# Ranked experts: the slot list's zero fill first, two weight pieces asked for in the routing, and the combine inside the experts' block

### What is the reference?

```python
def moe_swiglu(h, router_w, router_b, w1, w3, w2):
    logits = (h @ router_w) + router_b
    top_logit, top_idx = lax.top_k(logits, TOP_K)
    top_p = jax.nn.softmax(top_logit, axis=-1)
    ...
    for e in range(N_EXPERTS):
        y = y + gates[..., e:e + 1] * swiglu(h, w1[e], w3[e], w2[e])
    return y
...
x = layer_norm(DN_ALPHA * x + gt2 * channel_mixer(x * (1.0 + sc2) + sh2), ln_g[i, 1], ln_b[i, 1])
```

### Which lines change?

In the routing SP issues the zero fill before it waits for the ranks, and then asks for two weight pieces rather than six. The other four are the first that SP asks for in the experts' block. The combine's parts become methods of a class and run at the end of the experts' block; the scaling of x by DN_ALPHA goes to DVE's start in it. POOL waits there for the stores that ACT reports.

```diff
             @block.sync
             def _(sp):
+                sp.wait_ge(k.v_for_p.sem, k.v_for_p.at(1))
+                sp.dma_start(slots_d.rearrange("(p b) a -> p (b a)", p=r.zeros[0]), zero[:, :]).then_inc(k.loaded[4].sem, 16)
                 if ranked:
                     sp.wait_ge(r.ranked, 1)
                     r.after_ranks(sp)
-                sp.wait_ge(k.v_for_p.sem, k.v_for_p.at(1))
-                sp.dma_start(slots_d.rearrange("(p b) a -> p (b a)", p=r.zeros[0]), zero[:, :]).then_inc(k.loaded[4].sem, 16)
                 sp.wait_ge(k.loaded[4].sem, k.loaded[4].at(16))
...
+class Combine:
...
+    def gather(self, pool):
+        k, r = self.k, self.r
+        for q in range(NT):
+            pool.wait_ge(k.prod_v.sem, k.prod_v.at(q - 1))
+            for j in range(2):
+                pool.indirect_dma_start(
+                    out=self.yg[:, q % 2, j, :], out_offset=None, in_=r.out_d,
+                    in_offset=bass.IndirectOffsetOnAxis(ap=r.dest[:, 2 * q + j:2 * q + j + 1], axis=0)
+                ).then_inc(k.gathered[q % 2].sem, 16)
...
+    def scale_x(self, dve):
+        if self.alpha != 1.0:
+            dve.tensor_scalar(self.k.x[:, :, :], self.k.x[:, :, :], self.alpha, None, ALU.mult)
+            dve.drain()
...
-    HB = 64
+    HB, EARLY = 64, 2
...
         def after_ranks(sp):
-            for n in range(RING_M):
+            for n in range(EARLY):
                 load_piece(sp, n)
...
+            joined = Combine(k, r, k.mod[:, 1, 5 * KC:6 * KC, 0], DN_ALPHA, blocks)
...
-                    for n in range(RING_M, PIECES * E):
+                    for n in range(EARLY, PIECES * E):
                         load_piece(sp, n)
...
                     overflow_pairs(pool, r, body)
+                    pool.wait_ge(main_stored, 1)
+                    pool.wait_ge(over_stored, Signal.HEAD + 32 * OVER)
+                    joined.gather(pool)
...
                     overflow_pairs(pe, r, body)
+                    joined.turn(pe)
...
                         act.wait_ge(y_stored[a], 16 * BIG[E])
+
+                    act.sem_inc(main_stored, 1)
...
                     for n in range(3):
                         x_rounds(0, n)
+                    joined.scale_x(dve)
...
                     overflow_pairs(dve, r, body)
-
-        combine(k, r, k.mod[:, 1, 5 * KC:6 * KC, 0], DN_ALPHA)
+                    joined.add(dve)
+
+            joined.close()
```

More of the change, by code:

```diff
@@ L2270, in route @@
             k.stored[j].base += 32
[L2273 to L2324, removed]
@@ new lines, with __init__, add, add_tile @@
+class Combine:
+    def __init__(self, k, r, gate, alpha, stack):
+        self.k, self.r, self.gate, self.alpha = k, r, gate, alpha
+        self.yg = k.sb(f"{r.name}_yg", [P, 2, 2, D], stack=stack)
+    def gather(self, pool):
[11 more added lines that the diff above has]
+            dve.drain()
+    def add(self, dve):
+        k, r, yg, gate = self.k, self.r, self.yg, self.gate
+        def add_tile(q):
+            dve.wait_ge(k.prod_v.sem, k.prod_v.at(q + 1))
+            x = k.x[:, :, q * P:(q + 1) * P]
+            src = k.ps[:, q % 2 * 2:q % 2 * 2 + 2, :].rearrange("p a (c n) -> p (a c) n", n=P)
+            if gate is None:
+                dve.tensor_tensor(x, src, x, ALU.add).then_inc(k.free_v.sem, 1)
+            else:
+                for c in range(KC):
+                    ins = dve.scalar_tensor_tensor(x[:, c, :], src[:, c, :], gate[:, c:c + 1], x[:, c, :],
+                                                   ALU.mult, ALU.add)
+                ins.then_inc(k.free_v.sem, 1)
+        for q in range(NT):
+            a, b = yg[:, q % 2, 0, :], yg[:, q % 2, 1, :]
+            dve.wait_ge(k.gathered[q % 2].sem, k.gathered[q % 2].at(32 * (q // 2 + 1)))
+            dve.tensor_scalar(a, a, r.weight[:, q, 0:1], None, ALU.mult)
+            dve.drain()
+            dve.scalar_tensor_tensor(a, b, r.weight[:, q, 1:2], a, ALU.mult, ALU.add)
+            dve.drain().then_inc(k.v_for_t.sem, 1)
+            if q:
+                add_tile(q - 1)
+        add_tile(NT - 1)
+    def turn(self, pe):
+        k = self.k
+        for q in range(NT):
+            pe.wait_ge(k.v_for_t.sem, k.v_for_t.at(q + 1))
+            pe.wait_ge(k.free_v.sem, k.free_v.at(q - 1))
+            for c in range(KC):
+                mm = pe.transpose(k.ps[:, q % 2 * 2 + c // 4, c % 4 * P:c % 4 * P + P],
+                                  self.yg[:, q % 2, 0, c * P:(c + 1) * P], k.square("ident"))
+            mm.then_inc(k.prod_v.sem, 1)
+    def close(self):
+        k = self.k
@@ L2329, in combine, with _ @@
             k.gathered[j].base += 16 * NT
+def combine(k, r, gate, alpha):
+    with ExitStack() as s:
+        c = Combine(k, r, gate, alpha, s)
+        with k.nc.Block() as block:
+            @block.gpsimd
+            def _(pool):
+                c.gather(pool)
+            @block.vector
+            def _(dve):
+                c.scale_x(dve)
+                c.add(dve)
+            @block.tensor
+            def _(pe):
+                c.turn(pe)
+        c.close()
 def stage_hier(k, h):
@@ L2728, in stage_first_moe @@
             y_stored = [sem(f"y_stored{a}") for a in range(2)]
-            over_stored = sem("over_stored")
+            over_stored, main_stored = sem("over_stored"), sem("main_stored")
             def out_columns(o):
```

### Where does the old version spend its time?

The page is one execution under the profiler, slowest core; times in us unless marked ns, Lnnn a source line. Parts: engine busy times, 40 slices in busy tenths (PEclk is TensorE's granted clock), DMA queues, the critical chain, the costliest instruction groups (busy, mean ns, idle before and its releaser), DMA issues. The chain is left out here.

```text
span 3486.7 us, 58304 instructions
## 1 busy us (share of the span) xinstructions
PE 2895.4 (83%) x25919; PEld 1886.2 (54%) x25919; DVE 1115.9 (32%) x1781; ACT 537.9 (15%) x964; POOL 212.3 (6%) x200
## 2 busy tenths in 40 slices
PE   7998488898787799998559999994897876877874
PEld 2545387888523344444358889882343634544442
DVE  4323577778452001234501111103104723110112
ACT  0001233333111000001100000001102611000001
POOL 0110111111100000000010000001000001000000
PEclk8997699999978999997779999996898977999997
DMA  8622322211312722650169999511301007999994
GB/s 311 192 98 83 87 73 54 54 46 37 109 57 69 181 72 81 224 213 14 66 203 363 344 344 319 214 67 62 112 34 67 1 0 291 427 427 427 427 427 180
DMA packets 241556, 597.92 MB, mean 171 GB/s; under 512 B 24540, under 2 KB 131582, under 8 KB 225816
## 3 DMA queue, kind: packets, MB, share of 16 engines
q1 hardware_dynamic: 210008, 488.85, 37.8%
q0 software_dynamic: 17664, 51.97, 5.3%
q10 hardware_dynamic: 13632, 53.32, 3.9%
HBM read 547.25 MB, written 46.83 MB: 170 GB/s over the span
## 5 line engine op out<-in xcount | busy, mean ns | idle before, releaser
L1658 PE MATMUL ps<-ffn_h,ffn_wb 128*128 128x512 f32 x704 | 306.6, 599 | 33.2 <-DMA ffn_wb<-in_ffn_w 17.7
L2455 PE MATMUL ps<-hier_wb,hier_xt 128*64 128x256 f32 x2048 | 245.9, 397 | 74.1 <-DMA hier_wb<-in_expert_w_up 34.0
L2850 PE MATMUL ps<-moe_xt,moe_wb 128*128 128x152 f32 (+2 forms) x2112 | 303.5, 307 | 3.0 <-DMA moe_wb<-in_moe_w 1.3
L2850 PEld LDWEIGHTS ps<-moe_xt,moe_wb 128*128 128x128 f32 x2112 | 291.7, 192 | 16.2 <-issue 3.9
L2455 PEld LDWEIGHTS ps<-hier_wb,hier_xt 128*64 128x64 f32 x2048 | 162.8, 143 | 168.5 <-issue 72.8
L1658 PEld LDWEIGHTS ps<-ffn_h,ffn_wb 128*128 128x128 f32 x704 | 135.2, 192 | 204.7 <-issue 204.7
L868 PE MATMUL ps<-AT,X 64*64 64x64 f32 x4608 | 160.8, 226 | 33.8 <-DVE X L1160 29.8
L868 PEld LDWEIGHTS ps<-AT,X 64*64 64x64 f32 x4608 | 151.5, 141 | 47.0 <-DVE X L1160 33.8
L1726 PE MATMUL ps<-ffn_g,ffn_wd 128*128 128x512 f32 x352 | 153.0, 598 | 3.0 <-PEq L1617 3.0
L2471 PE MATMUL ps<-hier_wb,hier_actT 128*64 128x512 f32 x512 | 118.6, 605 | 17.7 <-DMA hier_wb<-in_expert_w_down 11.9
L3259 PE MATMUL ps<-in_u,in_wb 128*128 128x512 f32 x256 | 112.8, 603 | 10.0 <-PEq L3186 10.0
(11 more groups left out here) (527 smaller groups left out, 4097.2 us busy)
## 6 DMA issues: line engine op xcount, KB each, us to landing
moe_wb<-in_moe_w SPq DMA_DIRECT2D x54, 2048.0 KB, 11.2
hier_wb<-in_expert_w_gate SPq DMA_DIRECT2D x32, 2048.0 KB, 37.7
hier_wb<-in_expert_w_up SPq DMA_DIRECT2D x32, 2048.0 KB, 38.0
hier_wb<-in_expert_w_down SPq DMA_DIRECT2D x32, 2048.0 KB, 38.4
moe_wb<-in_moe_w SPq DMA_DIRECT2D x27, 1536.0 KB, 7.8
ada_late<-in_ada_w ACTq DMA_DIRECT2D x8, 3072.0 KB, 10.1
ffn_wb<-in_ffn_w SPq DMA_DIRECT2D x22, 1024.0 KB, 7.7
ada_rest<-in_ada_w POOLq DMA_DIRECT2D x64, 256.0 KB, 3.3
```

The costliest lines, as they stand in the source:

```text
L1658: mm = pe.matmul(k.ps[:, bank + q, :], wb[:, j, q, c, o * P:(o + 1) * P], h[:, c, :], start=c == 0, stop=c == KC - 1)
L2455: mm = pe.matmul(k.ps[both_halves(a), bank, 0:256], xs[:, c, :], wb[:, slot, at:at + 256], start=c == 0, stop=c == KC - 1)
L2850: mm = pe.matmul(k.ps[:, bank, 0:width], wb[:, slot, at:at + P], xs[:, c, 0:width], start=c == 0, stop=c == KC - 1)
```

### What were the times without the change?

| | |
|---|---|
| median of three runs | 3482.92 us (3474.37 to 3488.43) |
| the profiled execution | 3488.54 us, its span 3486.7 us |
| PE busy with matmuls | 2895.4 us (83% of the span) |
| DVE, ACT, POOL busy | 1115.9, 537.9, 212.3 us |
| six pieces in the routing | issue to landing 8.8 to 20.1 us, median 18.9 us |
| slot list's zero fill | issue to landing 12.0 us |

### Faster or slower?

Run time went down by 0.79%.

The changed kernel takes 3454.93 us (median of seven runs, 3443.53 to 3461.86) and the kernel before, run beside it, 3482.59 us. The ratio is 0.9921, with a 95% interval of 0.9903 to 0.9940: 27.5 us less, 21 to 34 by the interval. The profiled execution of the changed kernel took 3453.89 us, with a span of 3452.0 us.

The account below looks back on a forecast made before the run. At the experts' start the kernel was taken as bound by a chain in which PE only waits, the experts by PE; 23 us at the front plus 2 at the combine gave 25 us less, 3458 us, range 3447 to 3470.

Parts of the forecast that it names:

- 23 us at the front: From the routing's end to PE's start on gathered rows: PE gains 21 to 25 us, entered in the sum as 23.
- 2 at the back: At the combine: one meeting of the engines and a slow first gather go, 2 us less.
- POOL's start: At the routing's end: POOL's first gather comes at 1740 us instead of 1767, 27 us less.
- The gathers' traffic: At the experts' start: four weight pieces (7 MB) asked for beside the gathers add 2 to 6 us before PE begins.
- The slower ending that was feared: Gathers queue behind the weights, front gains nothing, PE's clock grant drops, about 20 us more: 3500 us; slower 0.06.
- The experts in between: Experts' stretch: runs as before, bound by PE, later pieces hidden, so the gain at its start reaches the end.
- The loss of clock: In the slower ending: PE granted 0.8 for two slices that now show 0.9, about 20 us more; slower 0.06.
- The scaling of x: Hidden behind the combine's gather before, it moves into DVE's idle time: nothing gained.
- The combine's start: Last store to combine's gather: most of 18 us are skipped overflow iterations on ACT and PE, which stay; 2 us go.
- The 2 us for a meeting: At the combine: one meeting of the engines and a slow first gather go, 2 us.

### Why was the prediction right in its time, and where a step missed?

The forecast was 3458 us, 3447 to 3470; measured were 3454.93. The direction, the two places and the time held, but the sum was made of 23 us at the front and 2 at the back, and the profiles show 20.6 and 9.6. That 25 us came so near 27.5 is in part luck: the front was put 2.4 us too high, which hides some of the 7.6 us by which the back was put too low. The main cause of the measured gain is at the front: the routing's block stayed open for SP, which issued six weight pieces and then waited for a small zero fill behind them. With those two steps alone changed, the kernel took 16.4 us less (10 to 22), and PE waited 18.6 us after DVE's end rather than 38.1. The rest came from the combine: put into the experts' block alone, it gave 11.5 us (6 to 17).

**POOL's start: right.** The forecast had its first gather 27 us sooner; it came 1.2 us after DVE's end instead of 28.6, 27.4 us sooner. Both steps of the front were needed. With the fill first and six pieces kept, the gather came 16.6 us after DVE, since the block now waited for SP to finish issuing; with two pieces and the fill behind them it came 9.6 us after.

**The gathers' traffic: named, but sized too small.** The forecast added 2 to 6 us to the 9.5 us from the first gather to PE's start. It was 16.4 us in the changed kernel, 6.9 more, and 14.7 to 17.4 us in the three kernels that had the fill first, or two pieces, or both, without the merged combine. So PE gained 20.6 us and not 21 to 25. The slower ending that was feared, rows landing only behind the whole backlog of weights, did not come. Before, the gathered rows landed, at the median, 5.8 us after their issue (1730 to 1780 us):

```profile
moe_xg<-moe_rows,moe_slot_token POOLq DMA_INDIRECT x2, 5.8
```

With the fill first and two pieces, the combine left as it was, they took 13.1 us (1725 to 1760 us), and the weight pieces in 22.9 us (2 MB) and 31.2 us (1.5 MB) at the median:

```profile
moe_wb<-in_moe_w SPq DMA_DIRECT2D x4, 2048.0 KB, 22.9
moe_wb<-in_moe_w SPq DMA_DIRECT2D x2, 1536.0 KB, 31.2
...
moe_xg<-moe_rows,moe_slot_token POOLq DMA_INDIRECT x2, 13.1
```

The rows overtake the weights' backlog but share the engines with it. The Trainium skill's page "DMA: Bandwidth & Descriptors", section "Queues, rings and completion order", says that each DMA engine takes turns between the queues that have work for it, a packet at a time; these rows agree.

**The experts in between: right.** They took 589.3 us before and 589.7 after, at a granted clock of 0.98 in both, so the gain at their start reached their end. The loss of clock that was weighed as a way to end slower is not there. The scaling of x, moved to DVE's start there, costs nothing that shows: DVE's first step on the first expert still begins 0.33 us after ACT's, as before.

**The combine's start: the step that failed.** The forecast said that most of the 18 us between the last overflow store and the combine's first gather were skipped overflow iterations on ACT and PE, and would stay, since POOL still waits for ACT's count; 2 us would go. The iterations were right, the engine was wrong. ACT is through, its stores landed, within 6.2 us in the changed kernel, while PE needs 20.3 us from its last turn of overflow rows to its next one. In the kernel before all engines met at the end of the block, so the gather waited for PE. In the changed one the gather, its landing and DVE's first weighting run while PE is still walking, and only PE's turns wait for it. That is why 9.6 us went. With PE's loop cut to one turn in the kernel before, and nothing else, the gather came 7.0 us after the store rather than 18.4, and the stretch from that store to the layer norm fell from 48.3 to 37.6 us, about 1 less than with the merge: PE's walk was the wait. What the merge leaves of the walk on the path is its last 4 us, DVE's rows being ready at 2359.8 and PE at 2363.93. The 2 us for a meeting are about the right size: in that one-turn kernel, which still has the meeting, the gather came 0.8 us later than in the changed kernel and took 1.5 us longer to issue.

Where PE's walk spends its time the kernel before shows: of the twelve branch instructions of its loop three took 3.8, 5.4 and 4.7 us, 13.9 of 17.8 us, two of them over skipped blocks and one at the loop's own turn; the others took 83 to 451 ns, and ACT's in the same loop 38 to 60 ns. In the 18.5 us after PE's last turn of overflow rows seven packets of instructions are fetched, 16 KB each (the view does not tell for which engine), five of them started within those three branches; the one-turn kernel, with one long branch, shows two. The Trainium skill's page "Runtime: NRT & Kernel Launch", section "Instruction fetch mechanics", says that a taken branch to a place outside the instructions already held makes the engine fetch from memory before it goes on. The packets within the long branches agree with it; that the fetches make up their whole length is argued and not shown.

### What carries over to other kernels?

A small transfer that a block's end waits for goes out ahead of large ones on its queue, and the large ones that need not be asked for in the block go after it: of the 20 us that the start of the experts gained, one step alone gave 6.8 and the other 13.0, as the step left out still held the block. When a block ends late after the last useful work, ask which engine arrived last and whether it had data to wait for; an engine idle under "issue" may be walking through skipped branches (its branch instructions, listed by source line, tell how long each took), and then it is enough to take its arrival off the others' path, or to cut its walk.

### What did the runs show of the hardware?

The branches of one loop differed widely on one engine: walking over seven skipped loop bodies took PE 17.8 us, 13.9 of them in three branches of 3.8 to 5.4 us, while its other nine took 0.08 to 0.45 us, and ACT's twelve in the same loop 0.04 to 0.06 us. SP's issuing of large transfers is not free once others are in flight: six pieces took it 21.7 us, single ones 0.39 to 6.49 us. And two row gathers, 0.6 MB in sum, which landed in 5.8 us alone, took 11 to 13 us beside 1.5 and 2 MB weight pieces, though they did not wait for those to finish.
